# A new order of work in the first stage, in the mixers' squares and in the last norm of a two-layer decoder step

### Which function is being tuned?

```python
def rms_norm(x, w):
    return x * rsqrt(mean(x * x, axis=-1) + 1e-6) * w

def swiglu(h, w_gu, w_down):
    gate, up = split(h @ w_gu, 2, axis=-1)
    return (silu(gate) * up) @ w_down

for li in range(2):
    h = h + 0.5 * swiglu(rms_norm(h, ffn1_norm[li]), ffn1_w_gu[li], ffn1_w_down[li])
    u = rms_norm(h, mix_norm[li])
    m, s = gla_mixer(u, ...) if li == 0 else hgrn2_mixer(u, ...)   # o = rms_norm(o, gn) * silu(g); m = o @ w_out
    h = h + m
    h = h + 0.5 * swiglu(rms_norm(h, ffn2_norm[li]), ffn2_w_gu[li], ffn2_w_down[li])
    h = h + sigmoid(rms_norm(h, ple_norm[li]) @ ple_w_gate[li]) * (p[li] @ ple_w_proj[li])
y = rms_norm(h, final_norm)
```

### Which lines change?

The program changes in five places. In the first stage the sample tokens are loaded ahead of the prompt, the prompt comes in four transfers of 256 columns (each with its own semaphore), copies from PSUM alternate between VectorE and ScalarE, and the squares are taken by ScalarE from the token-ordered input (one instruction per 128 tokens, with the sum over features as a by-product), put on a diagonal, and summed by the same product with ones; GpSimd's eight additions there go. TensorE starts the first unit at five tiles rather than six, and the norm's product moves from behind the first unit to behind the third. In the mixers the squares and gated products of output tiles 0 and 1 go ahead of the samples'. In every FFN's first seven-product tile one part copy goes ahead of an eviction and a silu. At the end the last tile's squares are not added by GpSimd but are a second operand of the products with ones. The functions `lower_bounds` and `token_sums` are only moved or new as shown.

```diff
 def token_loads():                                   # SyncE
-    sp.dma_start(XIN[:, 0:4, :], a["x_prompt"]...).then_inc(s["x_in"], 16)
     sp.dma_start(XIN[0:T_SAMPLE, 4, :], a["x_sample"]...).then_inc(s["x_in"], 16)
+    for i in range(XPARTS):
+        cols = slice(i * D // XPARTS, (i + 1) * D // XPARTS)
+        sp.dma_start(XIN[:, 0:4, cols], a["x_prompt"]...[:, :, cols]).then_inc(x_sem[i], 16)
...
 def norm(e, by_token=False):                         # TensorE
     pe.wait_ge(s["ssq_added"], 8 * e + 8)
     pe.wait_ge(s["h_done"], 8 * e + 7)
+    if e == 0:
+        pe.wait_ge(s["up_evicted"], 1)
+    sums = ssq if e else tG
     for hf in range(2):
-        mm = pe.matmul(ps[:, 4 + hf, 0:HALF], ones[:, :], ssq[...], start=True, stop=True)
+        mm = pe.matmul(ps[:, norm_bank(e) + hf, 0:HALF], ones[:, :], sums[...], start=True, stop=True)
...
-                if f == 0:
+                if f == 0 and e == 0:
+                    pe.wait_ge(s["h_done"], 5)
+                elif f == 0:
                     pe.wait_ge(s["h_done"], 8 * e + 6)
                 else:
                     pe.wait_ge(s["h_done"], 8 * e + 8)
-                    pe.wait_ge(s["rstd_done"], e + 1)
+                    if e:
+                        pe.wait_ge(s["rstd_done"], e + 1)
...
-                    if f == 0 and up == 0:
+                    if up == 0 and f == (0 if e else 1):
                         norm(e)
...
-        pe.wait_ge(s["ssq_added"], 8 * 8 + 8)        # TensorE, end of the program
-        pe.wait_ge(s["ssq_turned"], 1)
-        for c in range(5):
-            mm = pe.matmul(ps[0:cols, 6, c:c + 1], tokens, ones[:, 0:1], start=True, stop=True)
+        pe.wait_ge(s["ssq_added"], 8 * 8 + 7)
+        for i, sums in enumerate((ssq, tU)):
+            if i:
+                pe.wait_ge(s["sq_done"], 8 * 8 + 8)
+            pe.wait_ge(s["ssq_turned"], i + 1)
+            for c in range(5):
+                mm = pe.matmul(ps[0:cols, 6, c:c + 1], tokens, ones[:, 0:1], start=(i == 0 and c == 0), ...)
...
-            norm(e)                                  # ScalarE, head of each FFN
+            if e:
+                norm(e)
+            else:
+                token_sums()
+                up_out(0)
             for i, (t, sign) in enumerate(...):      # four copies u_diffs
                 act.activation(TD[:, t, 0, :], TDF[:, t, 1, :], ACT.Copy, scale=sign)
-            high_rows(0)
-            up_out(0)
+            if e:
+                high_rows(0)
+                up_out(0)
+            else:
+                norm(e)
+                high_rows(0)
             silu(0)
...
             for k in range(NK):
                 high_corner(k)
+                part_copy(k, 0)
                 if k == 0:
                     up_out(1)
                     silu(1)
-                part_copy(k, 0)
...
-            act.wait_ge(s["os_mm"], gi + 1)          # ScalarE, mixer
-            act.activation(O2[:, :, T_PROMPT:T], ps[:, 1, 0:P]..., ACT.Square)
             for j in range(4):
+                if j == 2:
+                    act.wait_ge(s["os_mm"], gi + 1)
+                    act.activation(O2[:, :, T_PROMPT:T], ps[:, 1, 0:P]..., ACT.Square)
                 act.wait_ge(s["o_mm"], 4 * gi + j + 1)
                 act.activation(O2[:, j, 0:T_PROMPT], ps[:, 4 + j, :], ACT.Square)
...
-        act.wait_ge(s["vec_made"], 1)                # ScalarE, first stage
+        def x_out(m):
+            act.wait_ge(s["x_turned"], m + 1)
+            act.wait_ge(s["h_done"], m)
+            act.activation(H[:, m, :], psf[...], ACT.Copy).then_inc(s["h_done"], 1)
+        def square(c):
+            act.activation(x, x, ACT.Square, accum_out=rstdT[0:rows, c:c + 1])
+        def square_sums(c):
+            act.activation(tG[0:rows, c * P:c * P + rows], turn[...], ACT.Copy, scale=rstdT[0:rows, c:c + 1])
         for m in range(KT_D):
-            tile_out(0, m, m)
-            if m in (1, 4):
-                high(m // 4)
+            if m % 2:
+                x_out(m)
+            if m == 0:
+                act.wait_ge(s["vec_made"], 1)
+            act.wait_ge(s["h_done"], m + 1)
+            high_out(0, m)
+            if m in (1, 6):
+                high(m // 6)
+        def token_sums():
+            for c in range(5):
+                square(c)
+            for c in range(5):
+                square_sums(c)
...
-            gate_out(0)                              # VectorE, head of each FFN
-            diffs_low()
-            sums(0)
-            sum2(0)
-            low_part(0, 0)
+            if e:
+                (as before)
+            else:
+                sums(0)
+                sum2(0)
+                diffs_low()
+                gate_out(0)
+                low_part(0, 0)
...
         for m in range(KT_D):                        # VectorE, first stage
-            if m + 1 < KT_D:
+            if m % 2 and m + 1 < KT_D:
                 x_out(m + 1)
             tile_low(0, m)
-            if m in (1, 5):
-                low(m // 4)
+            if m in (1, 6):
+                low(m // 6)
...
-            for m in range(KT_D):                    # GpSimd
+            for m in range(KT_D if e < 8 else KT_D - 1):
                 square_in(e, m, m, m == 0)
...
-        squares(0)
```

More of the change, by code:

```diff
@@ L51 @@
 UP_UNITS = 2 * PLAIN
+XPARTS = 4
 DOWN_UNITS = 3 * KT_D
@@ L194, in _build @@
     with ExitStack() as region:
+        sb("al8_free", [P, 2 * NF * T - 5 * D], F32, region)
         XIN = sb("x_tok", [P, 5, D], F32, region)
@@ L255, in _build @@
     names = (
-        "raw0 raw1 raw2 raw3 hi_made lo_made mm_units pc masks_made const_dma x_in w_gkup_in p_in s0_in out_y "
+        "raw0 raw1 raw2 raw3 hi_made lo_made mm_units pc masks_made tail_zero const_dma x_in x_in0 x_in1 x_in2 x_in3 w_gkup_in p_in s0_in out_y "
         "out_state dve_const pool_const ident_made x_turned h_done uh_done sq_done u_done ssq_added norm_mm "
@@ L268, in _build @@
     raw_sem = [s["raw0"], s["raw1"], s["raw2"], s["raw3"]]
+    x_sem = [s["x_in0"], s["x_in1"], s["x_in2"], s["x_in3"]]
     def pair(b):
@@ L397, in prod_no, with norm_bank, part_no @@
         return 7 * NK * F + min(max(n, 1), 7 * NK)
+    def norm_bank(e):
+        return 4 if e else 2
+    SAMPLE_PART = 3
+    def part_no(j):
+        return j + 1 if j < 2 else j + 2
     block = ctx.enter_context(nc.Block())
@@ L438, in token_loads @@
         def token_loads():
-            sp.dma_start(XIN[:, 0:4, :], a["x_prompt"][0].rearrange("(c p) d -> p c d", p=P)).then_inc(s["x_in"], 16)
             sp.dma_start(XIN[0:T_SAMPLE, 4, :], a["x_sample"].rearrange("b t d -> (b t) d")).then_inc(s["x_in"], 16)
+            for i in range(XPARTS):
+                cols = slice(i * D // XPARTS, (i + 1) * D // XPARTS)
+                sp.dma_start(XIN[:, 0:4, cols], a["x_prompt"][0].rearrange("(c p) d -> p c d", p=P)[:, :, cols])\
+                  .then_inc(x_sem[i], 16)
         def state_loads(gr):
@@ L560, in norm @@
             pe.wait_ge(s["h_done"], 8 * e + 7)
+            if e == 0:
+                pe.wait_ge(s["up_evicted"], 1)
+            sums = ssq if e else tG
             for hf in range(2):
-                mm = pe.matmul(ps[:, 4 + hf, 0:HALF], ones[:, :], ssq[:, hf * HALF:(hf + 1) * HALF], start=True, stop=True)
+                mm = pe.matmul(ps[:, norm_bank(e) + hf, 0:HALF], ones[:, :], sums[:, hf * HALF:(hf + 1) * HALF], start=True, stop=True)
             if by_token:
@@ L885, in mix @@
                 vt = gr.vt_per_head
-                pe.wait_ge(s["osq_made"], 5 * gi + (h + 1) * vt + 1)
-                pe.wait_ge(s["og_pre"], 5 * gi + (h + 1) * vt + 1)
+                pe.wait_ge(s["osq_made"], 5 * gi + max(part_no((h + 1) * vt - 1), SAMPLE_PART))
+                pe.wait_ge(s["og_pre"], 5 * gi + max(part_no((h + 1) * vt - 1), SAMPLE_PART))
                 for t0, t1, dst in ((0, T_PROMPT, ps[:, 4 + h, :]),
@@ L1002, in _ @@
         pe.wait_ge(s["dve_const"], 1)
-        pe.wait_ge(s["x_in"], 32)
+        pe.wait_ge(s["x_in"], 16)
         for m in range(KT_D):
+            if m % 2 == 0:
+                pe.wait_ge(x_sem[m // 2], 16)
             if m == 1:
@@ L1036, in _ @@
                     mm.then_inc(s["y_turned"], 1)
-        pe.wait_ge(s["ssq_added"], 8 * 8 + 8)
-        pe.wait_ge(s["ssq_turned"], 1)
-        for c in range(5):
-            cols = P if c < 4 else T_SAMPLE
-            tokens = rstd[:, c // 2 * P:c // 2 * P + P] if c % 2 else ssq[:, c * P:c * P + cols]
-            mm = pe.matmul(ps[0:cols, 6, c:c + 1], tokens, ones[:, 0:1], start=True, stop=True)
+        pe.wait_ge(s["ssq_added"], 8 * 8 + 7)
[4 more added lines that the diff above has]
+            for c in range(5):
+                cols = P if c < 4 else T_SAMPLE
+                t0 = (2 * i + c // 2) * P
+                tokens = rstd[:, t0:t0 + P] if c % 2 else sums[:, c * P:c * P + cols]
```

(83 more changed lines are left out.)

### What did one profiled run look like?

The page is one execution under the profiler, slowest core; times in us unless marked ns, Lnnn a source line. Parts: engine busy times, 40 slices in busy tenths (PEclk is TensorE's granted clock), DMA queues, the critical chain, the costliest instruction groups (busy, mean ns, idle before and its releaser), DMA issues. The chain is left out here.

```text
span 2270.2 us, 41770 instructions
## 1 busy us (share of the span) xinstructions
PE 2237.1 (99%) x17519; PEld 2185.9 (96%) x17519; DVE 1586.0 (70%) x2136; ACT 1086.0 (48%) x1567; POOL 410.2 (18%) x279
## 2 busy tenths in 40 slices
PE   7999999999999999999999999999999999999998
PEld 6999999988899999999999999998999999999998
DVE  7888843556568888644788884359678688887344
ACT  5555622343445555433555562255465455555234
POOL 5222100111121222010222210004022112220001
PEclk9999999999999999999999999999999999999999
DMA  3433333223242333323233333322332323343331
GB/s 115 112 94 100 99 100 94 83 77 116 75 112 80 109 96 99 104 84 105 66 93 111 95 96 96 107 66 63 92 112 85 98 80 107 93 110 95 94 94 49
DMA packets 385752, 213.33 MB, mean 94 GB/s; under 512 B 6959, under 2 KB 379342, under 8 KB 385566
## 3 DMA queue, kind: packets, MB, share of 16 engines
q1 hardware_dynamic: 385344, 210.59, 32.8%
q0 software_dynamic: 32, 0.03, 0.0%
q10 hardware_dynamic: 190, 0.05, 0.0%
HBM read 198.98 MB, written 11.67 MB: 93 GB/s over the span
## 5 line engine op out<-in xcount | busy, mean ns | idle before, releaser
L600 PE MATMUL ps<-u_diffs,w_high 128*128 128x272 f32 x2560 | 487.2, 288 | 2.7 <-ACT ps L1165 2.7
L600 PEld LDWEIGHTS ps<-u_diffs,w_high 128*128 128x128 f32 x2560 | 401.7, 188 | 3.5 <-issue 3.5
L600 PE MATMUL ps<-u_diffs,w_low 128*128 128x272 f32 x1280 | 368.9, 288 | 0.0
L1560 DVE TENSOR_TENSOR w_low<-w_raw,w_high 128x1024 fp32r<-128x1024 f32 x205 | 264.0, 1305 | 90.8 <-ACT w_high L1066 90.6
L2219 POOL TENSOR_TENSOR hidden<-t_gate,t_up 128x544 f32<-128x544 f32 x84 | 195.8, 2331 | 708.8 <-ACT t_gate L1188 708.8
L545 PE MATMUL ps<-hid_high,w_high 128*128 128x272 f32 x1408 | 290.7, 287 | 0.0
L545 PE MATMUL ps<-hid_high,w_low 128*128 128x272 f32 x1408 | 289.7, 288 | 0.0
L545 PE MATMUL ps<-hid_low,w_high 128*128 128x272 f32 x1408 | 289.3, 287 | 0.0
L600 PE MATMUL ps<-u_high,w_low 128*128 128x272 f32 x960 | 278.4, 290 | 0.0
L600 PE MATMUL ps<-u_high,w_high 128*128 128x272 f32 x960 | 275.4, 287 | 0.7 <-DVE w_low L1656 0.7
L600 PE MATMUL ps<-u_low,w_high 128*128 128x272 f32 x960 | 275.9, 287 | 0.0
(11 more groups left out here) (263 smaller groups left out, 4216.5 us busy)
## 6 DMA issues: line engine op xcount, KB each, us to landing
w_raw<-in_ffn_w_gu_dram SPq DMA_DIRECT2D x176, 512.0 KB, 5.1
w_raw<-in_ffn_w_down_dram SPq DMA_DIRECT2D x64, 512.0 KB, 4.6
w_raw<-in_hgrn_w_in_dram SPq DMA_DIRECT2D x32, 512.0 KB, 4.2
w_raw<-in_gla_w_in_dram SPq DMA_DIRECT2D x25, 512.0 KB, 4.0
w_raw<-in_ffn_w_down_dram SPq DMA_DIRECT2D x32, 384.0 KB, 4.3
w_raw<-in_ple_w_gate_dram SPq DMA_DIRECT2D x16, 512.0 KB, 4.7
states_s<-in_state_gla_dram SPq DMA_DIRECT2D x8, 512.0 KB, 5.7
out_gla_s_dram<-states_s SPq DMA_DIRECT2D x8, 512.0 KB, 3.5
```

Source lines behind the costliest of these rows:

```text
L600: mm = pe.matmul(ps[:, bank, 0:HALF], half_slot(w, base, h)[:, k * P:(k + 1) * P], x(k), start=start and k == 0 and part == 0, stop=k == K ...
L1560: dve.tensor_tensor(WL[:, slot, :], RAW[:, slot, :], WH[:, slot, :].bitcast(F32), ALU.subtract)\
```

### How fast was the old version?

| what | value |
|---|---|
| time, median of 3 runs (lowest to highest) | 2271.27 us (2270.37 to 2276.23) |
| the profiled execution: its own time / its span | 2271.89 us / 2270.2 us |
| TensorE busy | 2237.1 us (99%) |
| VectorE / ScalarE / GpSimd busy | 1586.0 / 1086.0 / 410.2 us |
| TensorE busy from 0 to 24 us | 10.51 us, granted clock 0.96 |
| TensorE busy from 24 to 40 us | 15.44 us, granted clock 0.84 |
| TensorE busy from 70 to 250 us | 180.00 us, granted clock 1.00 |
| TensorE busy from 2240 us to the end | 21.65 us of about 30, granted clock 0.84 |
| four plain units of the first FFN, first to last matmul begun | 23.98 to 52.47 us |
| vector loads (gains, bounds): last issued | 4.41 us |
| first weight load issued, behind the wait for the vector loads | 9.71 us |
| last output tile of features scaled by ScalarE | 2257.33 us, 0.51 us long |

### What happened to the run time?

Change in run time: -0.49%.

The changed kernel takes 2261.69 us (median of 5 runs, 2258.92 to 2264.32) against 2271.33 us before (median of 5 runs): 9.6 us less by the medians. The ratio of the runs is 0.9951 (95% interval 0.9940 to 0.9962), which is 11 us, with 8.6 to 13.6 us as its bounds. The profiled execution took 2261.69 us with a span of 2259.8 us, 10.4 us shorter than the profiled one before.

What follows compares the result with a forecast made beforehand. The prediction took TensorE, busy 99% of the span, to bound the kernel. First stage 8.5 plus mixers 0.8 minus end 2.1 gave 7.2 us less: 2264 us, range 2258.5 to 2268.5.

Steps and rivals of the forecast that it cites:

- The first stage: Start of the kernel: the second product, begun at 56.00 us before, should begin near 47.5 us, 8.5 us earlier.
- The start of the first unit and the clock: First weight unit: five tiles in at about 17.8 us, end near 26 us not 32.3, waiting on low parts, lower clock.
- The gains: First stage: the gains still arrive near 9.7 us, as the first weight load issued behind them shows.
- The new token sums on ScalarE and the break for `rstd`: First stage: sums of about 6.5 us fit beside units one and two; the 1.2 us break for `rstd` goes.
- The part copies: Four TensorE waits, 2.7 us in all: the copy waits for the first product, not the silu; nothing expected back.
- The mixers: TensorE's waits on the gated products are 1.2 us; perhaps 0.8 us comes back.
- The end: Last norm: the dropped addition ends about when the last transposes do; ten products in place of five add 2.1 us.
- The strongest way to a slower kernel: ScalarE's longer queue brings `rstd` late, seven-product tiles begin no earlier, the end still pays 2.1 us: 2273 us.

### Why was the prediction right, and which of its terms were off?

The prediction said 2264 us in a range of 2258.5 to 2268.5, and 2261.69 us was measured; it expected 7.2 us less, and it is 9.6 us by the medians. The main cause of the gain is that in the first stage the squares are no longer taken tile by tile and added up by GpSimd while VectorE makes the low parts for the first weight unit. The point to read it at is the start of the second product of the first tile that goes by seven products: 56.00 us before, 46.18 us in the changed kernel. With the tile squares and GpSimd's additions put back alone it was 55.32 us, so 9.14 us of the 9.82 us went. With nothing put back but GpSimd kept busy by additions whose sums nobody uses, it was 52.01 us. So most of it, 5.83 us, comes of GpSimd's additions beside VectorE by themselves, though here they ran without a pause, which they did not before. The rest of the 9.14 us came with ScalarE's eight squares, its 2.19 us of waiting for GpSimd, and a lower clock behind TensorE's stops. The kernel before with GpSimd's additions alone taken out was not run. By its own rows, four low parts and a weight's low half on VectorE, ahead of the copy that the first unit waited for, took 6.70 us, and at the durations of the changed kernel they would take 4.34 us. The 2.4 us between are an estimate of the direct share in the 5.11 us by which the unit begins earlier, without the stops and the clock that follow.

Point by point:

- **The first stage, forecast at 8.5 us, gave 9.8 us at that product and 9.4 us in the next tile.** The direction and nearly the size were right, the reason in the main was not. The prediction put the earlier start of the first unit down to the loads in four parts and the copies on two engines. With both put back the product still began at 48.34 us: they are worth 2.2 us of the 9.8, and the copies alone 0.8 us. (The 9.1 and the 2.2 us are each the price of one thing missing beside all others; they add up to more than the whole, so they overlap.) The prediction walked the queues with 0.75 us for every copy and split, the price with GpSimd silent, and so took in the gain without naming it: before, the eight low parts had a median of 1.22 us and reached 1.63 us, after they all took 0.78 us.
- **The start of the first unit and the clock.** The prediction let the first unit begin at 17.8 us, when five tiles are in, at the lower clock and with waits for low parts, and end near 26 us. Five tiles were in at 17.5 us, but TensorE's own transposes of all eight ran until about 18.9 us; the sixth was in at 18.8 us too, so starting at five tiles rather than six gave nothing. The unit began at 18.87 us and ended at 24.98 us, in full clock and without a wait: two misses that partly cancelled. TensorE ran transposes without a break from 9.76 us, so no idle stretch stood ahead of the unit. Before, 2.90 us of idle did, and the unit took 8.4 us in place of 6.1; by these rows the clock is 2.3 us of the gain. In a run of the changed kernel with TensorE held idle for 4.24 us ahead of the first unit, the first three units took 20.84 us in place of 18.14 us, 2.7 us more, with no low part missing.
- **The gains.** That the norm gains would arrive at 9.7 us whatever the order of the loads was right. They also held the transposes, which it did not say: TensorE waited 2.75 us for them and went on at 9.76 us.
- **The new token sums on ScalarE and the break for `rstd`.** That the sums would fit beside the plain units was right: they ran from 26.28 to 33.2 us, beside the second and third unit, and the norm's product followed the third at 37.01 us without a wait. The break of 1.17 us for `rstd` went, as forecast, and so did 0.71 us of waiting for the low half of a weight sum.
- **The part copies, forecast at nothing.** This is ScalarE's copy of the first of the seven products, which the change puts ahead of an eviction and a silu. The reading that it waits for that product, and not for the silu, held only where the product was itself late. In a kernel with the new first stage but the copy behind the silu, TensorE's wait at that place was 1.14 us, and 0.56 us with the copy ahead. In the second and fourth FFN, norm to norm, 0.14 to 0.28 us each came back (367.91 us before, 367.63 to 367.77 us in the six kernels with the copy ahead), in the third nothing.
- **The mixers, forecast at 0.8 us.** Each mixer works in two halves. From the gates of the first to its head norm it took 86.25 us before and 85.0 us in the five kernels with the new order and no lower-clock stretch there, so 1.25 us came back, and 0.4 us more behind the second half (58.61 to 58.21 us). In the changed kernel's own profile the first half shows a loss of 0.4 us, because its clock was granted at 0.87 from 500 to 510 us; the 1.5 us that it gained in the second are a lower-clock stretch that the execution before had there and it had not. In the second mixer nothing stands out.
- **The end, forecast to cost 2.1 us, cost 1.3 us.** Ten products take nearly twice as long as five (3.66 against 2.03 us to the logarithm), but the last transposes and the first product ran at 2.4 GHz in the changed kernel's profile (clock 0.98 from 2246.2 to 2246.9 us, 0.50 behind it), where before they ran at 1.2 GHz nearly throughout (0.52 from 2257.8 to 2260.6 us). From the last embedding's norm to the last logarithm the new end took 64.3 to 65.0 us over six kernels and the old one 63.4 and 63.6 us in two, so this part of the change is a loss in each.

The strongest way to a slower kernel that the prediction named, a late norm factor behind ScalarE's longer queue, did not come: the factor was ready at 40.4 us, 3.5 us ahead of the first seven-product product.

What stays open: why the lower-clock stretches in the mixers come in one execution and not in the next, whether the new order there makes them rarer, and so how much of the 9.6 us between the medians they make up. Both profiled executions had two of them, so the 10.4 us between those hold next to nothing of it.

### What carries over to other kernels?

When VectorE makes operands beside a busy GpSimd, read its durations for the same shape with GpSimd busy and idle before its queue is counted: the time to be won may be VectorE's, and moving a cheap sum off GpSimd can be worth more than a new order of loads (here 9.1 us against 2.2). Loading earlier pays only as far as the next thing that everything waits for, here the gains at 9.7 us. And where TensorE can run without a break into a stage, the clock is part of the gain.

### What did the runs show of the hardware?

With GpSimd kept busy by additions from SBUF, VectorE's operations that read two tiles of SBUF took about twice as long (a low part of 544 columns 1716 in place of 781 ns, a weight's low half of 1024 columns 1989 in place of 1223 ns), and a copy from PSUM as long as without (709 ns against 720). An operation on eight columns went from 163 to 1317 ns beside them, about the length of an addition. The one that was held could also be GpSimd: a weight's low half that VectorE began at 31.05 us, just ahead of an addition, took its usual 1.21 us, and that addition 2.36 us in place of 1.34. The Trainium skill, page "SBUF — State Buffer", section "Who interferes with whom", says that a VectorE instruction with two inputs in SBUF contends with a GpSimd instruction that reads SBUF, that one with at most one such input outside the two-port modes does not, and that the shared pair of ports is an exclusive lock; the trace agrees, with the numbers just given.

The granted clock fell in the mixers while the profile shows TensorE busy throughout: 10.00 us busy of 10 at a clock of 0.83 from 610 to 620 us in the kernel with the new first stage alone. Where the stretch near 1600 to 1620 us was missing (clock 1.00 in the kernel with VectorE's copies of the turned tiles put back), the first half of the second mixer took 134.30 us from the norm to its head norm, against 135.94 us before and 135.98 us after with it: one such stretch costs about 1.6 us. The same kernel's runs differ by that kind of amount: before, the run at 2276.55 us had a mean clock of 0.992 and that at 2270.64 us one of 0.996.
